# Causal attention: four projection items move between the attention units, and the gate moves behind them

### What is the reference?

```python
def moba_branch(h, w_in, w_out):                  # h: (1, 256, 1024), 8 heads of 128
    proj = h @ w_in                               # 1024 x 4096
    q, k, v, z = jnp.split(proj, [MOBA_WIDTH, 2 * MOBA_WIDTH, 3 * MOBA_WIDTH], axis=-1)
    shp = (B, S, MOBA_HEADS, MOBA_HEAD_DIM)
    o = moba_attention(q.reshape(shp), k.reshape(shp), v.reshape(shp))
    o = o.reshape(B, S, MOBA_WIDTH) * jax.nn.silu(z)
    return o @ w_out
```

### What does the change do?

The projection stage ends with item 11. The eight halves of z are done on PE at the odd steps 1 to 15 of the unit stage, into PSUM bank 5, each between the scores of the step and its transposes; the turned probabilities keep two banks instead of three. ACT copies z out as it is. Items 14 and 15 and the first two output items are split at steps 0, 5, 9 and 13. Outputs leave PSUM by a plain copy; Silu, the gate's product and the split of the output are done for two heads at a time behind the last unit, and the output projection starts on the first item when two of the four pairs of heads are split.

```diff
--- before.py
+++ after.py
@@ -572,7 +572,8 @@
         pool.wait_ge(*hi.at(m + 1 - parts.first))
         pool.tensor_tensor(l, slot_of(kind, i), h.bitcast(F), ALU.subtract).then_inc(read_of(kind, i), 1)
 
-    def pe_rows3(parts, kind, m0, HH, HL, k_first):
+    def pe_rows3(parts, kind, m0, HH, HL, k_first, k_item=lambda n: None):
+
 
         y, = sg.of("y_done")
         group, = sg.of("group")
@@ -581,6 +582,7 @@
             h3, l3 = (z.rearrange("p (c f) -> p c f", c=4) for z in (hi, lo))
             nh, kg = n // 2, n % 2
             pe.wait_ge(*read_done(kind, n))
+            k_item(n)
             for tb in range(2):
                 if n == 0:
                     k_first(tb)
@@ -1896,7 +1898,7 @@
 
     def pe_moba():
         group, evac = sg.here("group", "evac")
-        for n in range(16):
+        for n in range(12):
             hi, lo = mo.of(n)
             pe.wait_ge(*read_done("min", n))
             for b in range(2):
@@ -1916,8 +1918,8 @@
             act_hi(mo, "min", n, n, *(group.at(2 * n - 4) if n >= 3 else ()))
 
         act_hT(3, HH)
-        for n in range(16):
-            if n + 2 < 16:
+        for n in range(12):
+            if n + 2 < 14:
                 hi(n + 2)
             for b in range(2):
                 i = 2 * n + b
@@ -1926,18 +1928,16 @@
                 act.wait_ge(*group.at(i + 1))
                 if n < 8:
                     act.copy((qT if n < 4 else kT)[:, h, :], src).then_inc(evac.up(), 1)
-                elif n < 12:
+                else:
                     act.copy(va[:, b, (n - 8) * 256:(n - 7) * 256], src).then_inc(evac.up(), 1)
-                else:
-                    act.activation(zT[:, h, :], src, ACT.Silu).then_inc(evac.up(), 1)
             if n == 8:
                 act_gate([6, 7])
 
     def dve_moba():
         dve_hT(3, HH, HL)
         dve_next(3, 1)
-        for n in range(16):
-            if n + 2 < 16:
+        for n in range(12):
+            if n + 2 < 14:
                 dve_lo(mo, "min", n + 2, n + 2)
             if n == 0:
                 dve_ln_gain(3, turned_of(3))
@@ -1963,11 +1963,38 @@
     sS2 = [ar.get("S", 256) for _ in range(3)]
     pT2 = [ar.get("PT", 384) for _ in range(2)]
     stt2 = [SM[:, 8 * i:8 * i + 4] for i in range(4)]
-    OUT_AT = {3: 0, 7: 1}
+
+
+    Z_AT = {2 * k + 1: k for k in range(8)}
+    SPLIT_AT = {0: ("min", 14), 5: ("min", 15), 9: ("mout", 0), 13: ("mout", 1)}
+
+    def weights_at(kind, i):
+        return mo.of(i if kind == "min" else 16 + i)
+
+    def weights_free(kind, i):
+
+        z_mm, = sg.here("z_done")
+        if kind == "min":
+            return z_mm.at(2) if i == 15 else ()
+        return z_mm.at(4 + 2 * i) if i < 3 else rows3_end(0, 0)
+
+    def act_weights(kind, i):
+        w_hi, = sg.here("weights_hi")
+        act.wait_ge(*loaded(kind, i))
+        act.wait_ge(*weights_free(kind, i)) if weights_free(kind, i) else None
+        act.copy(weights_at(kind, i)[0], slot_of(kind, i)).then_inc(w_hi.up(), 1)
+
+    def dve_weights(kind, i, k):
+
+        w_hi, = sg.here("weights_hi")
+        h_, l_ = weights_at(kind, i)
+        dve.wait_ge(*w_hi.at(k))
+        dve.tensor_tensor(l_, slot_of(kind, i), h_.bitcast(F), ALU.subtract).then_inc(read_of(kind, i), 1)
 
     def pe_moba2():
         s_, s_in, nrm, tr, kept, o_, oc, o_lo = sg.here(
             "scores", "s_in", "normed", "p_turned", "p_kept", "o_done", "o_kept", "o_lo")
+        z_mm, z_in = sg.here("z_done", "z_in")
         for step in range(NU + 3):
             u = step
             if u < NU:
@@ -1976,14 +2003,22 @@
                 if u >= 3:
                     pe.wait_ge(*s_in.at(u - 2))
                 mm(PS[:, u % 3, 0:nk], qT[:, h, qb * 128:(qb + 1) * 128], kT[:, h, 0:nk], True, True).then_inc(s_.up(), 1)
+            if step in Z_AT:
+                k = Z_AT[step]
+                n, b = 12 + k // 2, k % 2
+                if b == 0:
+                    pe.wait_ge(*read_done("min", n))
+                if k:
+                    pe.wait_ge(*z_in.at(k))
+                projT3(*mo.of(n), b, HH, HL, PS[:, 5, b * 256:b * 256 + 256]).then_inc(z_mm.up(), 1)
             u = step - 2
             if 0 <= u < NU:
                 h, qb = UNITS[u]
                 pe.wait_ge(*nrm.at(u + 1))
-                if u >= 3:
-                    pe.wait_ge(*kept.at(u - 2))
+                if u >= 2:
+                    pe.wait_ge(*kept.at(u - 1))
                 for j in range(qb + 1):
-                    t = pe.transpose(PS[:, 3 + u % 3, j * 128:(j + 1) * 128], sS2[u % 3][:, j * 128:(j + 1) * 128], ident)
+                    t = pe.transpose(PS[:, 3 + u % 2, j * 128:(j + 1) * 128], sS2[u % 3][:, j * 128:(j + 1) * 128], ident)
                 t.then_inc(tr.up(), 1)
             u = step - 3
             if 0 <= u < NU:
@@ -1995,13 +2030,12 @@
                     t = mm(PS[:, 6 + u % 2, 0:128], va[:, j, h * 128:(h + 1) * 128], pT2[u % 2][:, j * 128:(j + 1) * 128],
                            j == 0, j == qb)
                 t.then_inc(o_.up(), 1)
-        pe.wait_ge(*o_lo.at(4))
-        pe_rows3(mo, "mout", 16, HH, HL, lambda tb: None)
+        pe_rows3(mo, "mout", 16, HH, HL, lambda tb: pe.wait_ge(*o_lo.at(2)), lambda n: pe.wait_ge(*o_lo.at(4)) if n == 1 else None)
 
     def dve_moba2():
         s_, s_in, mx, e_, nrm, o_, oc, o_hi, o_lo, y = sg.here(
             "scores", "s_in", "maxima", "exps", "normed", "o_done", "o_kept", "o_hi", "o_lo", "y_done")
-        tr, = sg.here("p_turned")
+        tr, z_silu, o_z = sg.here("p_turned", "z_silu", "o_gated")
         dve.wait_ge(fetched["causal"], 16)
         for step in range(NU + 3):
             u = step
@@ -2037,32 +2071,34 @@
                 h, qb = UNITS[u]
                 sl = slice(qb * 128, (qb + 1) * 128)
                 dve.wait_ge(*o_.at(u + 1))
-                dve.tensor_tensor(oT[:, h, sl], PS[:, 6 + u % 2, 0:128], zT[:, h, sl], ALU.mult).then_inc(oc.up(), 1)
-                if h % 2 and qb:
-                    c = slice(h - 1, h + 1)
-                    dve.wait_ge(*o_hi.at(h // 2 + 1))
-                    dve.tensor_tensor(HL[:, c, :], oT[:, c, :], HH[:, c, :].bitcast(F), ALU.subtract).then_inc(o_lo.up(), 1)
-            if step in OUT_AT:
-                n = OUT_AT[step]
-                h_, l_ = mo.of(16 + n)
-                dve.wait_ge(*sg["out_hi"].at(n + 1))
-                dve.tensor_tensor(l_, slot_of("mout", n), h_.bitcast(F), ALU.subtract).then_inc(read_of("mout", n), 1)
+                dve.tensor_copy(oT[:, h, sl], PS[:, 6 + u % 2, 0:128]).then_inc(oc.up(), 1)
+            if step in SPLIT_AT:
+                dve_weights(*SPLIT_AT[step], list(SPLIT_AT).index(step) + 1)
+
+        def gated(c):
+            dve.wait_ge(*z_silu.at(c + 1))
+            dve.wait_ge(*oc.at(4 * c + 4))
+            dve.tensor_tensor(oT[:, 2 * c:2 * c + 2, :], oT[:, 2 * c:2 * c + 2, :], zT[:, 2 * c:2 * c + 2, :],
+                              ALU.mult).then_inc(o_z.up(), 1)
+
+        def low(c):
+            m = slice(2 * c, 2 * c + 2)
+            dve.wait_ge(*o_hi.at(c + 1))
+            dve.tensor_tensor(HL[:, m, :], oT[:, m, :], HH[:, m, :].bitcast(F), ALU.subtract).then_inc(o_lo.up(), 1)
+
+        gated(0)
+        for c in range(4):
+            if c < 3:
+                gated(c + 1)
+            low(c)
         for n in (2, 3):
-            h_, l_ = mo.of(16 + n)
-            dve.wait_ge(*sg["out_hi"].at(n + 1))
-            dve.tensor_tensor(l_, slot_of("mout", n), h_.bitcast(F), ALU.subtract).then_inc(read_of("mout", n), 1)
+            dve_weights("mout", n, 3 + n)
         dve_ln(4, lambda k: y.at(k + 1), gated=gate_moba, mod=(mod2[1][:, 8:16], mod2[1][:, 0:8]))
         dve_next(4, 0)
 
     def act_moba2():
-        mx, e_, tr, kept, o_, oc, o_hi, out_hi = sg.here(
-            "maxima", "exps", "p_turned", "p_kept", "o_done", "o_kept", "o_hi", "out_hi")
-
-        def out(n):
-            act.wait_ge(*loaded("mout", n))
-            if n == 3:
-                act.wait_ge(*rows3_end(0, 0))
-            act.copy(mo.of(16 + n)[0], slot_of("mout", n)).then_inc(out_hi.up(), 1)
+        mx, e_, tr, kept, o_, oc, o_hi, z_mm, z_in, z_silu, o_z = sg.here(
+            "maxima", "exps", "p_turned", "p_kept", "o_done", "o_kept", "o_hi", "z_done", "z_in", "z_silu", "o_gated")
 
         for step in range(NU + 3):
             u = step
@@ -2080,17 +2116,29 @@
                 act.wait_ge(*tr.at(u + 1))
                 if u >= 2:
                     act.wait_ge(*o_.at(u - 1))
-                act.copy(pT2[u % 2][:, 0:nk], PS[:, 3 + u % 3, 0:nk]).then_inc(kept.up(), 1)
-            u = step - 3
-            if 0 <= u < NU:
-                h, qb = UNITS[u]
-                if h % 2 and qb:
-                    act.wait_ge(*oc.at(u + 1))
-                    act.copy(HH[:, h - 1:h + 1, :], oT[:, h - 1:h + 1, :]).then_inc(o_hi.up(), 1)
-            if step in OUT_AT:
-                out(OUT_AT[step])
-        out(2)
-        out(3)
```

(23 more changed lines are left out.)

### What did one profiled run look like?

How to read it: one execution, slowest core, us unless ns; L and a number is a source line. 1 busy time by engine, 2 the same in 40 slices (tenths; PEclk the granted TensorE clock), 3 DMA queues, 4 the chain that set the end, 5 groups by cost and what they waited for, 6 DMA issues and landing times.

```text
span 2724.0 us, 47867 instructions
## 1 busy us (share of the span) xinstructions
PE 2472.3 (91%) x19190; PEld 2210.6 (81%) x19190; DVE 1865.8 (68%) x3385; ACT 1320.0 (48%) x2251; POOL 457.9 (17%) x300
## 2 busy tenths in 40 slices
PE   7898887699999999988797799999999988878996
PEld 4896787699999999867787699999999768867895
DVE  3977798866666666555798866666666556457765
ACT  2326435755444545444435754555454434446533
POOL 1530062021111211000162011221111000000000
PEclk9999898899999999998898899999999998888998
DMA  7641343266656665543442266665666544314300
GB/s 294 249 175 72 140 140 109 78 232 218 212 206 217 222 223 207 207 159 120 150 145 98 97 225 217 218 218 207 216 226 217 186 164 162 110 60 159 121 1 16
DMA packets 64348, 455.69 MB, mean 167 GB/s; under 512 B 7136, under 2 KB 7264, under 8 KB 10624
## 3 DMA queue, kind: packets, MB, share of 16 engines
q1 hardware_dynamic: 60480, 438.40, 45.4%
q0 software_dynamic: 3648, 14.23, 1.5%
HBM read 451.55 MB, written 1.05 MB: 166 GB/s over the span
## 4 chain that ended last, share of the span: by engine, by line
PE 70%; DVE 14%; ACT 9%; issue 5%; POOL 1%; DMA 1%; DVEq 0%; ACTq 0%; POOLq 0%
PE PS L298 69%; ACT rows L1499 2%; ACT HI L1569 2%; DVE route L1397 1%; DVE route L1394 1%; DVE route L1404 1%; DVE route L1390 1%; DVE Cl L1596 1%; DVE route L1400 1%; DVE ring L335 1%; DVE route L1436 1%; ACT HI L1255 1%; DVE HT L1591 1%; DVE route L1453 1%; POOL LO L573 1%
## 5 line engine op out<-in xcount | busy, mean ns | idle before, releaser
L298 PE MATMUL PS<-h_part,HI 128*128 128x256 f32 x4576 | 855.9, 288 | 30.1 <-POOL LO L573 16.5
L298 PEld LDWEIGHTS PS<-h_part,HI 128*128 128x128 f32 x4576 | 741.8, 196 | 54.4 <-POOL LO L573 18.6
L298 PE MATMUL PS<-h_part,LO 128*128 128x256 f32 x2288 | 655.1, 286 | 0.0
L298 PEld LDWEIGHTS PS<-h_part,LO 128*128 128x128 f32 x2288 | 447.4, 196 | 0.0
L1525 POOL TENSOR_TENSOR TMP<-TMP,gT 128x512 f16<-128x512 f16 x192 | 228.0, 1187 | 1092.8 <-DVE TMP L1517 1092.8
L298 PE MATMUL PS<-HI,Ch 128*128 128x512 f32 x1024 | 342.1, 415 | 22.7 <-DVE Cl L1596 22.7
L1569 ACT CAST HI<-ring 128x1024 fp32r<-128x1024 f32 x256 | 267.9, 1047 | 195.1 <-PE PS L298 195.1
L1693 DVE TENSOR_TENSOR LO<-ring,HI 128x1024 fp32r<-128x1024 f32 x200 | 244.9, 1226 | 111.2 <-ACT HI L1255 111.2
L1705 DVE TENSOR_TENSOR LO<-ring,HI 128x1024 fp32r<-128x1024 f32 x200 | 244.6, 1223 | 110.6 <-ACT HI L1569 105.6
L298 PE MATMUL PS<-LO,Ch 128*128 128x512 f32 x1024 | 318.2, 392 | 0.0
L298 PE MATMUL PS<-HI,Cl 128*128 128x512 f32 x1024 | 316.6, 390 | 0.0
(11 more groups left out here) (381 smaller groups left out, 3909.1 us busy)
## 6 DMA issues: line engine op xcount, KB each, us to landing
ring<-w_uv SPq DMA_DIRECT2D x200, 1024.0 KB, 5.0
ring<-w_ada SPq DMA_DIRECT2D x40, 1024.0 KB, 5.2
ring<-w_up SPq DMA_DIRECT2D x28, 1024.0 KB, 4.8
ring<-w_down SPq DMA_DIRECT2D x28, 1024.0 KB, 4.9
ring<-w_ad SPq DMA_DIRECT2D x24, 1024.0 KB, 5.1
ring<-w_abin SPq DMA_DIRECT2D x16, 1024.0 KB, 4.9
ring<-w_wq SPq DMA_DIRECT2D x16, 1024.0 KB, 5.0
ring<-w_min SPq DMA_DIRECT2D x16, 1024.0 KB, 4.9
```

The costliest lines, as they stand in the source:

```text
L298: return pe.matmul(out, lhsT, rhs, start=start, stop=stop)
```

### How long did it take before?

| | |
|---|---|
| time, median of 3 runs | 2726.12 us (2724.16 to 2726.46) |
| time of the profiled execution | 2725.62 us |
| its span | 2724.0 us |
| PE busy | 2472.3 us (91%) |
| DVE busy | 1865.8 us (68%) |
| ACT busy | 1320.0 us (48%) |
| PE in the chain that ended last | 70% |
| last evacuation of the projection starts | at 2363.93 us |
| first matmul of the units starts | at 2364.60 us |
| first matmul of the output projection starts | at 2408.50 us |

### Did it help?

About level: a run takes 0.24% more time than it did.

The kernel with the change takes 2731.7 us (median of 17 runs, sixteen of them between 2730.76 and 2734.69) against 2725.38 us before (17 runs): ratio 1.0024, with a 95% interval of 1.0017 to 1.0030. That is 6.3 us or 0.24% slower. The seventeenth execution of the changed kernel took 4772.82 us and is not part of the ratio. The profiled execution took 2732.12 us, with a span of 2730.8 us.

A forecast was written before the change was run, and what follows sets the result against it. PE was taken to bound the projection stage and, once z is added, the unit stage, which DVE and its round trips with ACT had paced. Terms: -23.0 + 12.5 + 3 - 4 + 3 = -8.5 us, giving 2718 us, range 2709 to 2728.

The forecast's parts named there:

- The saving in the projection stage: Projection stage: eight halves of z at 2.88 us each leave it, all on the path, minus 23.0 us.
- The overlap of z with DVE's work: Unit stage: two units with z take PE about 5.1 us against 3.26; first half hidden, seven left, plus 12.5 us.
- The weight splits, 2.5 us each where they run under z: Unit stage: four splits instead of two; step 0 costs 4.4 us, the other three 2.5 each; 12 against 9, plus 3.
- The slow clock: Unit stage: PE stays at clock 0.50 during z, most halves cost twice 2.88 us, splits overlap nothing; about 2735 us.
- The gate behind the last unit (plus 3): Behind the last unit: PE waits for Silu with table load, gate product, high and low part, about 3 us more.
- The output's split out of the loop (minus 4): Unit stage: the high and low parts of the output leave the loop, minus 4 us.

### Why was the prediction wrong?

The forecast was 2718 us, 8.5 us faster; the time is 2731.7 us, outside of the range of 2709 to 2728, and the change is 6.3 us slower. The projection stage gave up its 23.0 us as forecast. The unit stage was to get 14.5 us longer and got 28.7 us longer (43.9 to 72.6 us), and there the forecast failed.

**The cause.** The change puts the gate's projection z, in eight halves of 24 matmuls, between the units on PE (a unit is the attention of one head for one block of 128 queries), but ties them into a closed loop with the units, so that they hardly run beside DVE's work. In every second step of the unit stage z stands ahead of the transposes and the product of the probabilities with v. DVE takes that product before it looks at the next scores; ACT's Exp waits for these; ACT's copy of z stands behind the Exp; and the next z waits for that copy. In the chain that ended last seven of the eight halves stand at full length, 27.3 us in all. Cutting the loop at either of two places shows what it costs: with ACT's copy of z one step earlier the kernel took 2722.22 us, 4.2 us below the kernel before, and with z behind the product with v and the scores issued one step ahead it took 2721.25 us, 5.1 us below. Both have a unit stage of 62.2 us, 10.4 us shorter than the change has it, and either turns the loss into a gain.

**The saving in the projection stage: right.** The block of PE work that ends that stage fell from 96.73 us (772 matmuls) to 73.70 us (580 matmuls).

**The overlap of z with DVE's work: this step failed.** The forecast took PE's work for two units with a half of z, 2.9 + 2.2 = 5.1 us, set it against the 3.26 us that two units took before, and called the larger one the limit: about 1.8 us for each of seven halves, plus 12.5 us. That is right only if z can fill the time in which PE waits for DVE, so z has to start while DVE works, and the forecast did not check the order of the three engines for it. In fact both wait in turn: DVE 24.3 us in total for the product with v (2.4 us before), PE 16.6 us in total for the copy of z. Of the 14.2 us by which the stage came out longer than forecast, 10.4 come back when this loop is opened at either place. The other 3.8 us stay with the loop open.

**The weight splits, 2.5 us each where they run under z: too low.** A split is ACT's high part and DVE's low part of one weight item. While it holds DVE, the next Exp waits, and with the Exp the copy of z. So PE idles 4.64 us at each of the three later splits instead of doing z. This is the loop again: with the copy one step earlier z starts 0.7 us after ACT has begun the split. Even then a split stands in the chain with some 4 us (1.81 us of ACT, 2.07 us of DVE, and the gaps between). Three times 4 instead of 2.5 would be 4.5 us, about the 3.8 us that stay with the loop open; that is an estimate, and no run takes a split away. With 3 of every 24 matmuls of z and the loop still closed the stage was 11.8 us longer than before, where the forecast for all but z was plus 2 us.

**The slow clock, named as the way to the other side: true in part, and a consequence.** The four halves behind a split took 4.2 to 4.6 us in the chain, the other three 3.1 us each at a granted clock of 1.00: 17.97 - 4 x 3.11 = 5.5 us for the slow clock. PE did nothing from 2381 to 2385 us, and in the next 4 us the mean granted clock was 0.57, between its two levels of 1.2 and 2.4 GHz. The Trainium skill says the same in "TensorE: Matmul & The Clock Gate", section "Part 1: The HAM clock gate": the engine falls to half rate when it has been idle and is released by activity. With the low parts of the splits on POOL, where z ran through the splits, the granted clock over the stage was 0.99 against 0.87, and the kernel took 2716.64 us, 8.8 us below the kernel before.

**The gate behind the last unit (plus 3): about right. The output's split out of the loop (minus 4): not measured alone.** From the last copy of turned probabilities to the first matmul of the output projection it was 2408.50 - 2405.19 = 3.3 us and is 2414.30 - 2408.54 = 5.8 us: plus 2.5. A part of it is a table load of 1.28 us for the Silu; before, the same load stood in the projection stage. For the output's split only the kernel before says something: two units with one took 2396.12 - 2391.22 = 4.9 us, the next two without 3.26 us. With three of the four splits ahead of the last unit that is 4.9 us, an estimate, near the 4 of the forecast.

**Not the cause: too much work for PE.** With z's order or copy changed and all its matmuls kept, the stage is 10.4 us shorter. With 3 of every 24 matmuls of z the kernel took 2714.67 us, 11.7 us below the kernel before; but the granted clock over the stage fell to 0.71 there, so that this run measures the length of z only roughly.

### What carries over to other kernels?

Idle time of an engine is room for other work only if that work can start while the idle time lasts. Before work is put into such a gap, follow the chain once around: what releases the inserted work, and what stands behind it in order on its own engine that others wait for. If the way leads back to its own next piece, most of its length is paid; an evacuation issued ahead of the other engine's next wait, or the inserted work placed behind what others wait for, opens the loop. Here one of the two was enough to turn a loss of 6.3 us into a gain of 4 to 5 us; what the forecast had too low for the splits stayed.

### What did the runs show of the hardware that was not expected?

A DVE instruction that has its operands in SBUF can be held by POOL until POOL's instruction ends. With a POOL subtraction of 128x2048 from 2362.26 to 2366.91 us, a DVE product of 128x128 with a scalar begun at 2363.06 us took 3.93 us instead of 0.29, and ended at 2366.99 us; over the stage that line's longest was 4.2 us, against 0.35 us in the changed kernel. Two DVE instructions that came before it in POOL's time, a maximum of 128x256 and a product of one column, took their usual 0.42 and 0.15 us. The same product takes 0.29 us for 128 columns and 0.35 us for 256, while the maximum takes 0.29 and 0.42 us: the product reads further columns about twice as fast. The Trainium skill gives a rule for this in "SBUF — State Buffer", section "Who interferes with whom": DVE and GpSimd share a pair of ports, a tensor_scalar in a two-port mode needs it, a tensor_reduce on trn2 never does, and the loser is blocked until the other has ended. By that rule, the trace agrees; that the product ran in such a mode is inferred from its speed and not recorded.
